# Moving thirteen units of the conditioning product from the input projection to the recurrent mixer's inverse

## The chip, the cores and the metric

The kernel runs on one core of one Trainium2 chip. The metric is the device time of one execution in microseconds (us); the kernel before has 1648.09 as the median of three runs (1645.93 to 1649.53).

## What is computed

One inference step of a two-layer decoder for 256 prompt tokens and 8 sample tokens (264 columns). Every sub-layer's norm is shifted, scaled and gated by numbers that come from the conditioning vector of its sequence (9 sequences). Layer 0 has one input projection for a short convolution (mixer A) and RWKV-7 time mixing (mixer B); then come a mixture of experts, a gMLP layer and a second mixture of experts.

```python
def modulation(c, w_mod, b_mod):
    m = jax.nn.silu(c) @ w_mod + b_mod
    return jnp.split(m[:, None, :], 6, axis=-1)
...
    for layer in range(DEPTH):
        sh1, sc1, g1, sh2, sc2, g2 = modulation(c, w['w_mod'][layer], w['b_mod'][layer])
        h = rmsnorm(x, ng[0]) * (1.0 + sc1) + sh1
        if layer % 2 == 0:
            y, nc, ns, nw = mixer_ab(h, conv_st[i], shift_st[i], wkv_st[i], w, i)
...
        x = x + g1 * rmsnorm(y, ng[1])
        h = rmsnorm(x, ng[2]) * (1.0 + sc2) + sh2
        f = moe(h, ...)
        x = x + g2 * rmsnorm(f, ng[3])
```

Only shift and scale of layer 0's first norm are needed before the input projection. The other ten of the twelve vectors are needed later: layer 0's first gate after the mixer, all others after that.

## The kernel before

The five engines' programs are written by hand, each in its own function, and meet at semaphores. Data lies with channels on the 128 partitions and the 264 tokens in the free dimension.

**The conditioning product.** `w_mod` is cut into 48 units of 1 MB. Eight units make a group, and six groups the two layers. A unit is four matmuls of 32 columns on 512 (`mod_units`, L662), which PE can run side by side, and eight units add up in one PSUM bank: bank 6 for even groups, bank 7 for odd ones. When a group is complete, DVE folds it (`mod_group`, L1432): it waits for `mod_mm`, transposes the bank, adds the bias and puts the result into `mod`. PE may start group g only when group g-2 is folded (`mod_row`).

**The load ring.** SP loads the weights of the mixers and of the conditioning in one fixed order, `mix_units` (L383), through a ring of five slots (`MSLOTS`). `mix_load(n)` first waits until load n-5 has been used. The order is that of the use on PE: eight units, then each of the 13 projection weights (256 columns each) followed by the units that `MOD_AT` gives it, then the remaining units, then the output weights. Among the loads stand constants, small vectors and the recurrent states (L461 to L468).

**The projection on PE** (L720) has 26 positions, one per tile of 128 columns, each of eight matmuls, two tiles per load. After every second tile come the units of that slot:

```python
                if pos % 2:
                    mod_units(MOD_AT[pos // 2], MOD_AT[pos // 2 + 1])
                beside_projection(pos)
```

`beside_projection` puts small products of mixer B between the tiles: transposes of the last tokens after position 14, the lora products after 16, 17 and 18, the key norm after 20, the bonus after 22. ACT copies each tile out of PSUM. After 14 tiles DVE mixes each token with the one before it (L1457 to L1461, signal `mixed`), ACT makes tanh and sigmoid of it (`lora_in`), and PE's lora product after position 16 waits for these and for DVE's copy of the last tokens (`tail_sb`). On DVE the fold of group 1 (L1453) stands ahead of that mixing, in program order.

**The recurrent part on PE** (L735 on): products of the sample tokens, transposes, two units, token transposes, two units, Gram products, two units, and then the inverse of a triangular matrix in levels k = 1 to 5. A level is `level_z` for two halves t (with a Gram product for later beside it in levels 1 to 3), two units (levels 1 to 4) and `level_d` for both halves. Between z and d and between levels DVE masks and subtracts out of PSUM. A product of a level is 16 matmuls of 64x64.

POOL meanwhile updates the sample tokens' states: it writes three vectors to DRAM, reads them back repeated over the partitions (`spread`, L553, six transfers of 256 KB, twice), works on the state in two halves and stores it.

Of the kernel before, what the change touches and what calls it, by code (L numbers as in the profile page):

```python
# [54 lines left out]
PROJ_TILE = [2 * u + i for u in PROJ_ORDER for i in range(2)]  # L55
MOD_PART = 2 * DT
NMOD = 6 * DT
MOD_AT = [8, 10, 12, 14, 16, 18, 20, 22, 24, 26, 28, 30, 32, 34]
NPAIR = NE // 2
EBODY = 4  # L60
NTURN = NPAIR // EBODY
# [105 lines left out]
def build(nc, ins, outs):  # L167
# [12 lines left out]
    with ExitStack() as ctx:  # L180
# [149 lines left out]
        S = {}  # L330
# [54 lines left out]
        def mod_loads(a, b):  # L385
            for u in range(a, b):
                mod_unit.append(len(mix_units))
                mix_units.append(("mod", w_mod[u], 4))

        mod_loads(0, MOD_AT[0])  # L390
        for u in range(PROJT // 2):
            proj_unit.append(len(mix_units))
            mix_units.append(("proj", ab_w_in[PROJ_ORDER[u]], DT))
            mod_loads(MOD_AT[u], MOD_AT[u + 1])
        mod_loads(MOD_AT[-1], NMOD)
        U_ABO = len(mix_units)
# [9 lines left out]
        N0 = len(mix_units)  # L406
# [9 lines left out]
        def mix_view(n):  # L416
            return ring[:, n % MSLOTS, :].rearrange("p (a n) -> p a n", a=mix_units[n][2])
# [9 lines left out]
        def _(sp):  # L427
            def load(dst, src, s):
                sp.dma_start(dst, src).then_inc(S[s], 16)
# [21 lines left out]
            def mix_load(n):  # L451
                if n >= MSLOTS:
                    wait_used(n - MSLOTS)
                sp.dma_start(ring[:, n % MSLOTS, :], mix_units[n][1]).then_inc(mload[n % MSLOTS], 16)
# [7 lines left out]
            for n in range(13, 16):  # L462
                mix_load(n)
            load(small[:, V_ROUTER:NSMALL], small_v[:, V_ROUTER:NSMALL], "small2_in")
            for n in range(16, 34):
                mix_load(n)
            load(ring[:, 11, :], state_cols, "swkv_in")
            load(ring[:, 6, :], state_rows, "swkv_in")  # L468
            for n in range(34, N0 - 2):
                mix_load(n)  # L470


# [168 lines left out]
        def _(pe):  # L641
# [6 lines left out]
            def arrived(n):  # L648
                pe.wait_ge(mload[n % MSLOTS], 16 * (n // MSLOTS + 1))
# [12 lines left out]
            def mod_units(a, b):  # L662

                for u in range(a, b):
                    g, c = u // DT, u % DT
                    arrived(mod_unit[u])
                    if c == 0 and g >= 2:
                        pe.wait_ge(S["mod_row"], g - 1)
                    w = mix_view(mod_unit[u])
                    for j in range(4):  # L670
                        last = mm(psum[32 * j:32 * j + 32, 6 + g % 2, :], cT[:, c, :], w[:, j, :], c == 0, c == DT - 1)
                    last.then_inc(S["mod_mm"], 1)
# [4 lines left out]
            sum_squares(0)  # L677
            mod_units(2, MOD_AT[0])
            pe.wait_ge(S["sd_ready"], 1)
# [40 lines left out]
            for pos in range(PROJT):  # L720
                m, n = PROJ_TILE[pos], proj_unit[pos // 2]
# [8 lines left out]
# [3 lines that stand above are left out]
# [12 lines left out]
                       proj[64 * o:64 * o + 64, 4 + q:21 + q:16, NPR + b])  # L745
            mm(psum[:, 4, 0:2 * QT * NSA], blk, s_prod.rearrange("p a n -> p (a n)")).then_inc(S["samp_mm"], 1)

            pe.wait_ge(S["mod_row"], 4)
            pe.wait_ge(S["tail_ready"], 1)
            for q in range(QT):  # L750
                last = tr(psum[0:10, 7, q * P:(q + 1) * P], conv_in[:, 8 + q, NPR - 2:T])
            last.then_inc(S["tail_tr"], 1)
            mod_units(34, 36)

            pe.wait_ge(S["svec_sb"], 1)
            pe.wait_ge(S["samp_sb"], 1)
# [4 lines left out]
                        last = tr(psum[:, 3 * t + v, q * P:(q + 1) * P], src[:, q, t * P:(t + 1) * P])  # L761
            last.then_inc(S["tok_tr"], 1)
            pe.wait_ge(S["tail_sb"], 2)
            mod_units(36, 38)
            pe.wait_ge(S["ops_ready"], 1)
            pe.wait_ge(S["tok_sb"], 2)

# [45 lines left out]
                for q in range(QT):  # L813
                    last = tr(psum[:, 4 + t, q * P:(q + 1) * P], A_[:, q, t * P:(t + 1) * P])
            last.then_inc(S["atok_tr"], 1)
            mod_units(38, 40)

            for k in range(1, 6):
                for t in range(2):
                    if k == 1:  # L820
                        pe.wait_ge(S["xy0"], t + 1)
                    level_z(t, k)
                    if k <= 2 and t == 0:
                        if k == 1:
                            pe.wait_ge(S["atok_sb"], 1)
                        else:
                            pe.wait_ge(S["gram_sb"], 3)
                        gram(k - 1, 2, 4, 0)
                        gram(k - 1, 3, 4, 256).then_inc(S["gram_mm"], 1)
                    elif k == 3 and t == 0:  # L830
                        pe.wait_ge(S["gram_sb"], 4)
                        gram(0, 4, 4, 0)
                        gram(1, 4, 4, 256).then_inc(S["gram_mm"], 1)
                    elif k == 5:
                        if t == 0:
                            pe.wait_ge(S["gram_sb"], 5)
                        token_blocks(4 + t, t, L2T, Vtok).then_inc(S["rv_mm"], 1)
                if k <= 4:
                    mod_units(38 + 2 * k, 40 + 2 * k)
                for t in range(2):  # L840
                    level_d(t, k)

# [300 lines left out]
            for pos in range(16):  # L1143
                n = U_GMI + pos // 2
# [219 lines left out]
        def _(dve):  # L1364
# [67 lines left out]
            def mod_group(g):  # L1432

                l = g // 3
                dve.wait_ge(S["mod_mm"], DT * (g + 1))
                V.transpose(modT.rearrange("p a c s -> p (a c s)"), psum[:, 6 + g % 2, :]).then_inc(S["mod_row"], 1)  # L1436
                dve.wait_ge(S["mod_row"], g + 1)
                for a in range(2):
                    part = g % 3 * 2 + a
                    m, new, bias = mod[:, l, part], modT[:, a, :, 0:NSEQ], over(b_modT[:, l, part], NSEQ)  # L1440
                    if part % 3 == 0:
                        last = V.tensor_tensor(m, new, bias, ALU.add)
                    else:
                        v(V.scalar_tensor_tensor(m, new, 2.0 - part % 3, bias, ALU.add, ALU.add))
                        last = V.tensor_tensor(m, m, over(ngT[:, l, part // 3 * 2 + part % 3 - 1], NSEQ), ALU.mult)
                    last.then_inc(S["mod_set"], 1)
                dve.wait_ge(S["mod_set"], 2 * (g + 1))
# [16 lines left out]

            dve.wait_ge(S["tail_tr"], 1)
            V.tensor_copy(sh_out, psum[0:NSEQ, 2:6, :].rearrange("p a b -> p (a b)")[:, 0:PB]).then_inc(S["tail_sb"], 1)
            mod_group(2)


            dve.wait_ge(S["lora_sb"], 1)  # L1470
# [38 lines left out]
            dve.wait_ge(S["proj_sb"], PROJT)  # L1509
            V.tensor_tensor(y_a, conv_t, conv_in[:, 4:8, :], ALU.mult).then_inc(S["conv_done"], 1)  # L1510
            dve.wait_ge(S["conv_done"], 1)
            mod_group(3)

            dve.wait_ge(S["exp_ready"], 1)
            pr = slice(0, NPR)
# [29 lines left out]
                last = V.tensor_copy(PC[:, c, :], cs[:, :, c * CH + CH - 1])  # L1545
            last.then_inc(S["ops_ready"], 1)
            dve.wait_ge(S["ops_ready"], 1)
            dve.wait_ge(S["shift_out"], 48)
            dve.wait_ge(S["tok_tr"], 1)
            for t in range(2):  # L1550
# [77 lines left out]
            for k in range(1, 6):  # L1628
                for t in range(2):
                    level_z(t, k)  # L1630
                    if k <= 2 and t == 0:
                        gram_masks(2 + k, ((L2T[:, k - 1], 0, C_UPS), (R1T[:, k - 1], 256, C_UPI)))
                    elif k == 3 and t == 0:
                        gram_masks(5, ((R2T[:, 0], 0, C_UPI), (R2T[:, 1], 256, C_UPI)))
                for t in range(2):
                    level_xy(t, k)
                if k in (1, 4):
                    mod_group(4 + k // 4)
            chunk_values(0)
            for c in range(NCH):  # L1640
                chunk_state(c)
# [205 lines left out]
```

## Time and profile before

| | us |
|---|---|
| median of three runs | 1648.09 |
| the profiled execution, device time | 1648.78 |
| its span | 1646.7 |
| PE busy in the span | 1533.0 (93%) |
| DVE busy | 602.1 (37%) |
| ACT busy | 307.7 (19%) |
| POOL busy | 116.6 (7%) |

The profile shows one execution. PE is TensorE with its matmuls, PEld its weight loads, DVE VectorE, ACT ScalarE, POOL GpSimd and SP the engine that issues the weight loads. Position 0 of the projection starts at 34.9 us, the sample products of the recurrent part at 169.3, level 1 of the inverse at 189.3; by 400 us the kernel is in the first expert loop. The mean share of the DMA engines is 75.2% for SP's queue and 4.9% for POOL's. A timeline row has start, duration, engine, line, operation, tiles, and in brackets the idle time of the engine ahead of it with what ended it. A mean over the span says little here, since the two expert loops take most of it; what counts is the stretch from 30 to 250 us.

### The profile page before, as it was taken

To read this page: it belongs to the slowest core of one execution; us is meant where nothing else is said; L and a number is where in the kernel's file an instruction comes from. 1 tells how busy PE (TensorE), PEld (TensorE's weight loads), DVE (VectorE), ACT (ScalarE), POOL (GpSimd) and SP (SyncE) were. 2 spreads that over 40 slices of the span, in tenths; PEclk is the share of its full clock that TensorE was granted. 3 is DMA by queue.
4 is the path that set the end of the run, shared out by engine and by line. 5 is a ranking of instruction groups with operands and counts; after the bars stand their busy time and mean duration, and the time that the engine had idled before them with its cause. 6 is when DMAs were issued, how large, how long until landed. Compare 5 with 4: busy or idle time off the path is not lost.

```text
span 1646.7 us, 29097 instructions
## 1 busy us (share of the span) xinstructions
PE 1533.0 (93%) x10971; PEld 1080.4 (66%) x10971; DVE 602.1 (37%) x1552; ACT 307.7 (19%) x609; POOL 116.6 (7%) x123
## 2 busy tenths in 40 slices
PE   5999878799999999999998799799999999999994
PEld 2667557586666666666766688676666666667662
DVE  2046554343333333333334222523333333333333
ACT  1012002321111111111111321321111111111112
POOL 0000260010000000000000000000000000000000
PEclk8999898989999999999999899799999999999997
DMA  9897873338999999999993631369999999999941
GB/s 386 334 367 293 292 254 127 159 121 350 399 396 404 412 400 401 410 407 398 394 400 147 260 129 69 108 236 411 394 407 406 408 411 401 409 403 407 394 180 27
DMA packets 81444, 523.21 MB, mean 318 GB/s; under 512 B 14298, under 2 KB 14426, under 8 KB 21104
## 3 DMA queue, kind: packets, MB, share of 16 engines
q1 hardware_dynamic: 68400, 495.12, 75.2%
q0 software_dynamic: 12992, 27.35, 4.9%
q8 instruction: 39, 0.64, 0.2%
q14 instruction: 13, 0.11, 0.0%
HBM read 537.18 MB, written 4.74 MB: 329 GB/s over the span
## 4 chain that ended last, share of the span: by engine, by line
PE 92%; DVE 3%; ACT 2%; issue 2%; DMA 1%; SPq 0%; POOL 0%; DVEq 0%; ACTq 0%
PE psum L643 85%; PE psum L646 7%; DMA ring<-in_w_mod 1%; ACT arena L1174 1%; ACT L1174 1%; DVE arena L1416 1%; DVE hT L1401 0%; ACT rstd L1174 0%; DVE hT L1407 0%; DVE hT L1408 0%; DVE xT L1421 0%; ACT ring L1174 0%; DVE arena L1646 0%; DVE ring L1436 0%; DVE arena L1770 0%
## 5 line engine op out<-in xcount | busy, mean ns | idle before, releaser
L643 PE MATMUL psum<-ring,arena 128*64 128x256 f32 (+2 forms) x5552 | 705.3, 410 | 2.3 <-ACT arena L1174 2.3
L643 PEld LDWEIGHTS psum<-ring,arena 128*64 128x64 f32 (+1 forms) x5552 | 369.3, 138 | 294.6 <-issue 158.7
L1174 ACT ACTIVATE arena<-psum 128x512 f32<-128x512 f32 (+4 forms) x468 | 216.4, 497 | 1064.6 <-PE psum L643 539.8
L643 PE MATMUL psum<-arena 128*128 128x264 f32 (+2 forms) x2096 | 321.8, 323 | 14.6 <-issue 12.2
L643 PEld LDWEIGHTS psum<-arena 128*128 128x128 f32 (+1 forms) x2096 | 298.1, 238 | 48.7 <-issue 46.2
L1743 DVE TENSOR_TENSOR arena<-arena,psum 128x264 f32<-128x264 f32 x528 | 224.7, 429 | 46.6 <-PE psum L643 26.6
L643 PE MATMUL psum<-hT,ring 128*128 128x264 f32 x928 | 218.6, 395 | 13.2 <-DVE hT L1401 11.4
L643 PEld LDWEIGHTS psum<-hT,ring 128*128 128x128 f32 x928 | 179.0, 195 | 55.3 <-issue 17.7
L1770 DVE COPY arena<-psum 128x512 f32<-128x512 f32 x64 | 44.3, 692 | 274.6 <-PE psum L643 274.6
L603 POOL DMA_INDIRECT arena<-h_rows,slot_idx x68 | 67.5, 993 | 996.6 <-DVE slot_idx L1732 939.9
L646 PEld LDWEIGHTS psum<-K,arena 128*128 128x128 f32 (+3 forms) x937 | 106.9, 147 | 35.8 <-issue 31.6
L646 PE MATMUL psum<-K,arena 128*128 128x128 f32 (+3 forms) x937 | 122.9, 270 | 4.5 <-DVE side_mem L1523 2.3
L1729 DVE CUSTOM_DVE_ANT_0 arena<-arena,K 128x264 f32<-128x264 f32 x68 | 29.4, 433 | 196.2 <-ACT arena L1174 196.2
L1766 DVE SCALAR_TENSOR_TENSOR arena<-arena,psum 128x256 f32<-128x256 f32 x64 | 30.7, 480 | 163.8 <-PE psum L643 163.8
L643 PE MATMUL psum<-ring 128*32 128x512 f32 (+1 forms) x448 | 58.2, 616 | 17.0 <-DMA ring<-in_w_mod 14.7
L643 PE MATMUL psum<-arena,ring 64*64 64x64 f32 (+2 forms) x576 | 60.7, 281 | 4.6 <-DVE hT L1623 2.8
L643 PEld LDWEIGHTS psum<-arena,ring 64*64 64x64 f32 (+1 forms) x576 | 54.0, 180 | 10.6 <-issue 3.2
L643 PE MATMUL psum<-hT,K 128*128 128x264 f32 x120 | 36.8, 471 | 22.1 <-ACT hT L1174 18.4
L643 PEld LDWEIGHTS psum<-hT,K 128*128 128x128 f32 x120 | 27.7, 236 | 31.8 <-ACT hT L1174 19.7
L643 PEld LDWEIGHTS psum<-ring 128*32 128x32 f32 (+1 forms) x448 | 13.2, 119 | 44.3 <-issue 33.4
L1724 DVE TENSOR_TENSOR arena<-K,arena 88x384 f32<-88x384 f32 x68 | 37.0, 545 | 11.5 <-ACT arena L1174 9.2
L1174 ACT ACT_TABLE_LOAD x30 | 38.5, 1283 | 2.0 <-DVE ring L1426 1.3
(189 smaller groups left out, 464.8 us busy)
## 6 DMA issues: line engine op xcount, KB each, us to landing
ring<-in_moe_w_gate SPq DMA_DIRECT2D x128, 1024.0 KB, 9.3
ring<-in_moe_w_up SPq DMA_DIRECT2D x128, 1024.0 KB, 10.7
ring<-in_moe_w_down SPq DMA_DIRECT2D x128, 1024.0 KB, 7.6
ring<-in_w_mod SPq DMA_DIRECT2D x48, 1024.0 KB, 8.9
ring<-in_ab_w_in SPq DMA_DIRECT2D x13, 1024.0 KB, 7.7
ring<-in_gm_w_in SPq DMA_DIRECT2D x8, 1024.0 KB, 6.9
ring<-in_ab_w_out SPq DMA_DIRECT2D x4, 1024.0 KB, 6.1
ring<-in_gm_w_out SPq DMA_DIRECT2D x4, 1024.0 KB, 4.8
```

Source lines behind the costliest of these rows:

```text
L603: pool.indirect_dma_start(xg[jj % 2], None, h_rows[l], bass.IndirectOffsetOnAxis(slot_idx[:, jj:jj + 1], 0), bounds_check=T - 1, oob_is_er ...
L643: return nc.tensor.matmul(out, lhsT, rhs, start=start, stop=stop)
L646: return nc.tensor.transpose(out, in_, ident[0:in_.shape[0], 0:in_.shape[0]])
L1174: return nc.scalar.activation(out, in_, func, **kw)
L1416: v(V.tensor_tensor(y, y, wide(), ALU.mult))
L1724: V.tensor_tensor(slotsel[0:TR], iota, over(p, CAP), ALU.is_equal).then_inc(S["sel"], 1)
L1729: V.tensor_tensor_reduce(sel_tok, selT[jj], K[:, C_IOTA:C_IOTA + T], 1.0, float(NO_ROW), ALU.mult, ALU.add, idxf[:, jj:jj + 1]).then_inc(S ...
L1743: V.tensor_tensor(yacc[:, c, :], yacc[:, c, :], psum[:, back_bank(c), 0:T], ALU.add).then_inc(S["cb_add"], 1)
L1766: V.scalar_tensor_tensor(ghid, gsil, wt[:, b:b + 1], psum[:, 1, 0:DE], ALU.mult, ALU.mult).then_inc(S["ghid"], 1)
L1770: V.tensor_copy(gout[:, 512:D], psum[:, 3, :]).then_inc(S["os_b"], 1)
```

## The change

`MOD_AT` gives each projection weight one unit instead of two. Thirteen units leave the projection. In the recurrent part 3 stand before the token transposes, 5 before the Gram products, 4 before level 1, 4 each in levels 1 to 3 and 3 in level 4, where everywhere 2 stood. The folds of groups 2 to 5 move on DVE, and SP's loads are in the new order, with the states behind load 26 instead of load 33.

```diff
-MOD_AT = [8, 10, 12, 14, 16, 18, 20, 22, 24, 26, 28, 30, 32, 34]
+MOD_AT = list(range(8, 22))
...
-            for n in range(16, 34):
+            for n in range(16, 27):
                 mix_load(n)
             load(ring[:, 11, :], state_cols, "swkv_in")
             load(ring[:, 6, :], state_rows, "swkv_in")
-            for n in range(34, N0 - 2):
+            for n in range(27, N0 - 2):
                 mix_load(n)
...
-            pe.wait_ge(S["mod_row"], 4)
+            pe.wait_ge(S["mod_row"], 2)
             pe.wait_ge(S["tail_ready"], 1)
...
-            mod_units(34, 36)
+            mod_units(21, 24)
...
-            mod_units(36, 38)
+            mod_units(24, 29)
...
-            mod_units(38, 40)
+            mod_units(29, 33)
...
                 if k <= 4:
-                    mod_units(38 + 2 * k, 40 + 2 * k)
+                    mod_units(29 + 4 * k, min(33 + 4 * k, NMOD))
...
             V.tensor_copy(sh_out, psum[0:NSEQ, 2:6, :].rearrange("p a b -> p (a b)")[:, 0:PB]).then_inc(S["tail_sb"], 1)
-            mod_group(2)
...
             dve.wait_ge(S["conv_done"], 1)
-            mod_group(3)
...
             dve.wait_ge(S["ops_ready"], 1)
+            mod_group(2)
...
-                if k in (1, 4):
-                    mod_group(4 + k // 4)
+                if k in (1, 3, 4):
+                    mod_group({1: 3, 3: 4, 4: 5}[k])
```

Three places show the order. The first is PE around position 16 of the projection in the changed kernel, from position 14 on. `ring 32x512` are a unit's matmuls, `hT,ring 128x264` a tile's, `K,arena 9x128` the transposes of the last tokens and `arena,small` the lora product.

```order
L643 MATMUL psum<-hT,ring 128x264 [waits proj_sb,mload2]
L643 MATMUL psum<-hT,ring 128x264 x7
L646 MATMUL psum<-K,arena 9x128 [waits proj_sb,const2_in]
L646 MATMUL psum<-K,arena 9x128 x13
L643 MATMUL psum<-hT,ring 128x264 [waits proj_sb]
L643 MATMUL psum<-hT,ring 128x264 x7
L643 MATMUL psum<-ring 32x512 [waits mload3]
L643 MATMUL psum<-ring 32x512 x3
L643 MATMUL psum<-hT,ring 128x264 [waits proj_sb,mload4]
L643 MATMUL psum<-hT,ring 128x264 x7
L643 MATMUL psum<-arena,small 128x264 [waits tail_sb,lora_in,small2_in]
```

Before, the same tiles had two units in each slot, and the sixteenth unit stood behind position 7. Now it stands behind position 15, one tile ahead of the lora product. The second place is DVE from the fold of group 1 to the mixing and the copy of the last tokens, in both kernels:

```order
L1436 STREAM_TRANSPOSE ring<-psum 128x512
L1444 SCALAR_TENSOR_TENSOR mod<-ring,small 128x72
L1445 TENSOR_TENSOR mod<-mod,small 128x72
L1442 TENSOR_TENSOR mod<-ring,small 128x72
L1457 TENSOR_TENSOR arena<-arena 128x14x255
L1458 TENSOR_SCALAR arena<-arena 128x14
L1459 TENSOR_TENSOR arena<-small,arena 128x14x8
L1461 SCALAR_TENSOR_TENSOR arena<-arena,small 128x264 x14
L1466 COPY ring<-psum 9x1792
```

Nothing moved in these rows, but the first of them waits for sixteen units, and those are done later in the program. The third place is PE from the transposes behind the sample products (`K,ring 10x128`) over the token transposes (`K,arena`) to the Gram products, as a difference; a unit is four matmuls.

```order
 L646 MATMUL psum<-K,ring 10x128 x4
-L643 MATMUL psum<-ring 32x512 x8
+L643 MATMUL psum<-ring 32x512 x12
 L646 MATMUL psum<-K,arena 128x128 x24
-L643 MATMUL psum<-ring 32x512 x8
+L643 MATMUL psum<-ring 32x512 x20
 L643 MATMUL psum<-arena,ring 64x64 x16
 L643 MATMUL psum<-ring,arena 64x64 x16
```

Three units stand where two stood (12 matmuls for 8), and five where two stood (20 for 8). The later slots go from 8 matmuls to 16, the last to 12.

## Rows read from the trace of the kernel before

**Rows 1.** Timeline of PE, projection: start, duration, operation, records, idle time ahead

```profile
34.90 9.13 PE L643 MATMUL psum<-hT,ring 128*128 128x264 f32 x32 [4.77 <-DVE hT L1401]
...
43.97 1.92 PE L643 MATMUL psum<-ring 128*32 128x512 f32 x16
45.82 7.39 PE L643 MATMUL psum<-hT,ring 128*128 128x264 f32 x32
...
99.00 1.92 PE L643 MATMUL psum<-ring 128*32 128x512 f32 x16
...
115.31 2.04 PE L643 MATMUL psum<-arena,small 64*128 64x264 f32 x8
...
139.49 1.94 PE L643 MATMUL psum<-arena,K 128*128 128x264 f32 x8
```

**Rows 2.** Timeline of DVE, the same stretch

```profile
73.47 0.72 DVE L1436 STREAM_TRANSPOSE ring<-psum 128x512 f32<-128x512 f32 x1 [38.67 <-PE psum L643]
...
74.64 0.23 DVE L1442 TENSOR_TENSOR mod<-ring,small 128x72 f32<-128x72 f32 x1
...
99.62 3.88 DVE L1457 TENSOR_TENSOR arena<-arena 128x3570 f32<-128x3570 f32 x1 [24.76 <-ACT arena L1174]
...
142.55 0.71 DVE L1489 TENSOR_SCALAR arena<-arena 128x1056 f32<-128x1056 f32 x1 [10.06 <-ACT arena L1174]
...
165.64 1.26 DVE L1510 TENSOR_TENSOR hT<-ring 128x1056 f32<-128x1056 f32 x1 [2.60 <-ACT ring L1174]
```

**Rows 3.** Timeline of ACT, last step of the lora inputs

```profile
111.81 0.42 ACT L1174 ACTIVATE arena<-arena 128x264 f32<-128x264 f32 x1
```

**Rows 4.** Waits of PE, 165 to 275 us: total, times, longest

```profile
PE psum L643 <- issue: 14.5, 7, 3.7
```

**Rows 5.** Timeline of PE, recurrent part

```profile
169.25 0.49 PE L646 MATMUL psum<-K,arena 128*32 128x128 f32 x3 [2.28 <-DVE side_mem L1523]
...
176.46 2.88 PE L643 MATMUL psum<-ring 128*32 128x512 f32 x16
...
199.60 1.92 PE L643 MATMUL psum<-ring 128*32 128x512 f32 x14 [2.29 <-issue]
201.45 3.59 PE L643 MATMUL psum<-arena 64*64 64x64 f32 x114
205.81 1.44 PE L643 MATMUL psum<-arena 64*64 64x64 f32 x43 [0.77 <-issue]
...
212.29 3.41 PE L643 MATMUL psum<-ring 128*32 128x512 f32 x16
...
226.55 3.43 PE L643 MATMUL psum<-ring 128*32 128x512 f32 x16
...
236.33 1.92 PE L643 MATMUL psum<-ring 128*32 128x512 f32 x16
```

**Rows 6.** DMA view, 184 to 200 us: queue, packets, MB, share

```profile
q1 hardware_dynamic: 461, 3.40, 71.9%
q0 software_dynamic: 386, 1.24, 27.9%
q8 instruction: 2, 0.03, 1.0%
```

**Rows 7.** Stretch 20 to 40 us: PE, PEld, DVE, ACT, POOL, clock, DMA share, GB/s

```profile
20.00:40.00 20.00, 11.15 (x51) 4.85 (x48) 6.72 (x15) 0.58 (x2) 0.00 (x0) 0.66 1.01 421
```

**Rows 8.** Tile `in_w_mod`, loads issued 178 to 191 us

```profile
DMA to landing us min/median/max: 5.3/14.3/17.0
```

**Rows 9.** DMA view, 216 to 228 us

```profile
q1 hardware_dynamic: 287, 2.10, 56.8%
q0 software_dynamic: 461, 1.40, 36.6%
```

**Rows 10.** Timeline of POOL: first state product, second spread

```profile
200.51 2.35 POOL L569 TENSOR_TENSOR ring<-ring 128x1024 f32<-128x1024 f32 x1 [18.86 <-DMA ring<-vec_scratch]
...
211.97 1.08 POOL L558 DMA_DIRECT2D ring<-vec_scratch  x2 [0.29 <-POOL ring L573]
```

## The prediction

> Unit means one of the 48 loads of `w_mod`, position one of the 26 column tiles of the input projection, both counted from 0. Times in microseconds (us) are those of the profiled execution before: span 1646.7, device time 1648.78, which is 0.69 above the median of the runs, 1648.09. A measurement of this kernel can tell about 0.2%, 3.3 us, from no change.
>
> **What bounds the kernel now.** I read PE's timeline first. In the projection it is closed: eight matmuls twice, then two units, without idle time [rows 1]. A unit costs there (45.82 - 43.97) / 2 = 0.93, so the thirteen that leave are worth 12.0 if PE alone sets this stage. Does it? DVE's timeline [rows 2] says that DVE waits for PE's side, in three places: before the fold of group 1 (38.67), for the key norm (10.06) and for the last tiles (2.60). But one order on DVE matters: the fold of group 1 (73.47) stands ahead of the token mixing (99.62), and PE's lora product (115.31) waits for what ACT makes of that mixing [rows 3].
>
> In the recurrent part the view of waits names no engine: 14.5 us of PE's idle time in seven gaps end by "issue" [rows 4]. The timeline shows what they are [rows 5]: from the gap before 199.60 to that before 205.81 PE runs 14 + 114 = 128 matmul records, each with a weight load: 256 instructions between two gaps. The DMA view of 184 to 200 has an instruction queue that brought 0.03 MB in two packets [rows 6]. So I read these gaps as PE waiting for its own code, a block at a time. Units have few instructions and long matmuls, so a unit in the right place hides part of such a gap.
>
> The third thing is the load stream. Alone, the DMA engines move 421 GB/s [rows 7]; a unit of 1.05 MB takes 2.49. Beside POOL's transfer of the sample vectors (`spread`) the loads get 3.40 MB in 16 us [rows 6], 4.93 a unit, and units asked for at that time took 14.3 (median) to land [rows 8]. Beside the second `spread` and the state stores they got 2.10 MB in 12 us [rows 9], 5.99 a unit. Before the change this hurts nobody, since ten units are left after the spread begins.
>
> **The change, part by part.**
>
> *Projection.* Six units go before position 13 is done: 99.00 - 6 x 0.93 = 93.4. The mixing could start then, but the fold of group 1 needs 16 units, and the sixteenth now stands behind position 15, not behind position 7. From 99.00 to 115.31 PE ran four units, positions 14 to 16 and the small transposes, 16.31; with two units 14.46. So position 16 ends at 107.9, and the sixteenth unit, one tile (7.39 / 2 = 3.70) earlier, at 104.2. DVE's fold takes 1.40 (73.47 to 74.87), the mixing starts at 105.7 in place of 99.62, and ACT is done at 112.23 + 6.1 = 118.3. PE waits from 107.9 to 118.4 and starts the lora product 3.1 later than before. Everything behind it on PE waits too. After its idle 4.77 before 34.90 the first pair of tiles took 9.13 in place of 7.39 [rows 1], with a granted clock of 0.66 on the mean of 20 to 40 [rows 7], so partly at 1.2 GHz; I charge that 1.74 again: +4.8. Then two slots with one unit less (-1.85) to the key-norm product at 139.49: +3.0, and two more to the last tile: +1.1. DVE's chain from 142.55 ends 3.0 later, at 166.0, before the last tile's copy (165.64 + 1.1). Behind that copy the fold of group 3 is gone (-1.40). The sample stage, 169.25 before, starts 0.3 earlier. **Of 12.0 us 0.3 are left.** Bounds: -2.0 if the clock does not fall, +1.5 if it stays low for twice as long.
>
> *Folds on DVE.* Group 2 now stands before the value copy, groups 3 and 4 behind levels 1 and 3. Each is 1.40, and the units behind which PE runs (at least 2.8 a level) cover it; if not, 1.40 is added each time. The state matrices are asked for a few us earlier, behind position 13 as before: nothing.
>
> *The units before level 1.* There stand 3 + 5 + 4 = 12 units where 6 stood. The ring holds five, 21 to 25, so unit 26 is asked for when unit 21 is done, near 177.6 (176.46 - 0.3 + half of 2.88), and lands after 5.3, the shortest of [rows 8], at 182.9. Now the stream is the clock. Until POOL has its first spread, 200.5 [rows 10], 17.6 us at 4.93 bring 3.57 units. Until the second is issued at 212.0, 11.5 us at 2.49 bring 4.62. The second spread and the state stores behind it (six transfers of 256 KB and four of 128 KB, 2.1 MB) at 1.40 MB per 12 us [rows 9] last about 18 us more; there the loads get one unit in 4.93 to 5.99: 3.3 units. So at 230 the stream stands 11.49 units behind unit 26, and unit 40, the last of level 2, lands 2.51 x 2.49 later at 236.2; PE is done with it at 237.1. Before, level 2's units were done at 212.29 + 3.41 = 215.70 [rows 5]. **+21.4**. PE cannot be what is late there: unit 36 lands at 221.9, and from the end of one level's units to the next PE took 226.55 - 215.70 = 10.85, code gap included, which gives 233.7.
>
> *Levels 3 and 4.* By then the ring is full again. Three units more, two at 0.93 to 1.71 (3.41 / 2, the slow pair) and one at 0.93: +3.4. The two in level 3 can lie over part of that level's gap, 3.7 at most; half of that: -1.9.
>
> The sum is 21.4 + 3.4 - 1.9 = 22.9; the 0.3 is in it, as an earlier start of the stream. 1648.78 + 22.9 = 1671.7, on the scale of the median **1671**. Nothing later changes: output weights, expert loads and the loops follow 22.9 later.
>
> The Trainium skill ("DMA: Bandwidth & Descriptors", Specifications) limits a core's transfers from HBM to about 358 GB/s. By that, an estimate, a unit takes 2.9 alone, and the seven that come alone cost 3 us more: 1674. The row has 421 GB/s [rows 7], so I keep 2.49.
>
> The skill ("Runtime: NRT & Kernel Launch", Instruction fetch mechanics) says that code comes in blocks of 256 instructions and that crossing a boundary is mostly hidden. The spacing of 256 agrees with the rows; that it is hidden does not, with 14.5 us of gaps. By the rule there is no gap for a unit to lie over, and the sum would be 1673.
>
> Both ends of what the trace does not show, the stream with thirteen units more: if POOL takes nothing from it, unit 40 lands at 182.9 + 14 x 2.49 = 217.8 and PE's own work decides (next part); if every unit until 233 needs 5.99, it lands some 5 later. I took the measured shares, since the spread runs over the same 20 us.
>
> **The rivals.**
>
> *PE's own time is the price.* If the loads keep up, PE still runs 12.0 to 22 us of units (0.93 or 1.71 each) among the levels, less what lies over the gaps, about half of 14.5: +5 to +12, 1653 to 1660. For it: beside the second spread the engines were not quite full (56.8 and 36.6% [rows 9]). Against: units asked for beside the first took up to 17.0 [rows 8].
>
> *The gaps swallow the units (faster).* If every unit is in place when PE asks for it, and lies over a code gap, 12.0 of units replace up to 14.5 of gaps, and with the -2.0 of the projection the kernel gains 4: 1644. It decides at level 2: unit 40 must have landed by 216. Against it: the stream needs 217.8 even alone, and the gaps follow the count of instructions, not the units.
>
> *Code comes later still.* With the DMA engines full for 50 us, the blocks come later too; if the seven gaps last 3.7 each instead of 2.1 on the mean, 11 us more: 1682.
>
> *Nothing comes of it.* The thirteen units are moved and each hides as well as before, 1648. It needs PE's wait at position 16 and the full stream to be wrong at once.
>
> **How the numbers follow.** Forecast (1660 to 1680) 0.62, PE's own time 0.18, code later 0.12, gaps swallow the units 0.04, nothing 0.04. Slower is the sum of the first three, 0.92. The range goes from the middle of the second case to just beyond the third, 1656 to 1684.
>
> **What the profile after would show.** Right: the mixing at L1457 starts near 106 with a long wait for PE ahead of it in the fold; PE idle near 10 us before the lora product, ended by ACT or DVE; the sample stage at about 169; among the twelve units and in level 2, waits of PE for `ring<-in_w_mod`, more than 15 us in all, where there are none now; level 4's units end near 260 in place of 238. Wrong: projection ends near 157; or units between the levels start without waiting for DMA; or "issue" falls by ten and nothing takes its place.

## The result and the profile after

The changed kernel takes **1676.56 us** (median of four runs, 1674.12 to 1677.06), the kernel before in the same comparison 1647.01. The ratio is 1.0176, with a 95% interval of 1.0157 to 1.0194: 29 us slower, between 26 and 32. The profiled execution took 1676.96, with a span of 1674.9 in place of 1646.7, so the two profiles differ by 28.2.

PE's timeline after, around the lora product (start, duration, operation, records, idle time ahead and what ended it; compare [rows 1]):

```profile
104.26 3.83 PE L643 MATMUL psum<-hT,ring 128*128 128x264 f32 x16
118.10 3.85 PE L643 MATMUL psum<-arena,small 64*128 64x264 f32 x8 [10.02 <-ACT arena L1174]
121.89 6.11 PE L643 MATMUL psum<-hT,ring 128*128 128x264 f32 x16
...
171.27 0.49 PE L646 MATMUL psum<-K,arena 128*32 128x128 f32 x3 [1.71 <-DVE side_mem L1521]
```

DVE's timeline, the fold of group 1 and the mixing (compare [rows 2]):

```profile
104.39 0.72 DVE L1436 STREAM_TRANSPOSE ring<-psum 128x512 f32<-128x512 f32 x1 [69.75 <-PE psum L643]
...
105.83 3.88 DVE L1457 TENSOR_TENSOR arena<-arena 128x3570 f32<-128x3570 f32 x1
```

And the stretch 112 to 127 us (PE, PEld, DVE, ACT, POOL busy, granted clock, DMA share, GB/s):

```profile
112.00:127.00 15.00, 8.90 (x21) 6.51 (x22) 9.11 (x27) 4.00 (x8) 1.05 (x2) 0.54 0.03 5
```

In the kernel before the same stretch, and the tile behind the lora product, read:

```profile
112.00:127.00 15.00, 15.00 (x74) 10.59 (x73) 9.05 (x27) 4.21 (x11) 0.95 (x2) 1.00 0.91 360
```

```profile
117.28 3.83 PE L643 MATMUL psum<-hT,ring 128*128 128x264 f32 x16
```

The fold waits for PE until 104.39, the mixing starts at 105.83 in place of 99.62, and PE stands idle for 10.02 ahead of the lora product. The granted clock of 112 to 127 us is 0.54 in place of 1.00, so mostly the lower level of 1.2 GHz: the lora product takes 3.85 in place of 2.04, the next tile 6.11 in place of 3.83. The DMA engines move 5 GB/s meanwhile, because the ring is full and PE empties no slot. The sample stage starts 2.0 *later* than before, though thirteen units have left the projection.

PE's waits between the sample stage and the group norm, 165 to 305 us (total, times, longest; before, there was no wait for a unit, and 14.5 of issue [rows 4]):

```profile
PE psum L643 <- DMA ring<-in_w_mod: 16.4, 6, 6.8
PE psum L643 <- issue: 8.2, 5, 3.4
```

PE's timeline in the recurrent part (compare [rows 5]):

```profile
194.57 1.94 PE L643 MATMUL psum<-ring 128*32 128x512 f32 x8 [6.81 <-DMA ring<-in_w_mod]
199.92 1.94 PE L643 MATMUL psum<-ring 128*32 128x512 f32 x8 [3.41 <-DMA ring<-in_w_mod]
...
222.43 1.07 PE L643 MATMUL psum<-ring 128*32 128x512 f32 x8 [1.86 <-DMA ring<-in_w_mod]
...
231.60 0.27 PE L643 MATMUL psum<-arena 64*64 64x64 f32 x2 [3.41 <-issue]
...
241.59 1.07 PE L643 MATMUL psum<-ring 128*32 128x512 f32 x8 [2.48 <-DMA ring<-in_w_mod]
...
264.89 2.78 PE L643 MATMUL psum<-ring 128*32 128x512 f32 x24
...
300.22 3.89 PE L643 MATMUL psum<-hT,K 128*128 128x264 f32 x8 [0.68 <-ACT arena L1174]
```

The DMA view of 184 to 200 us (queue, packets, MB, share; compare [rows 6]):

```profile
q1 hardware_dynamic: 400, 2.91, 65.6%
q0 software_dynamic: 473, 1.55, 36.3%
```

Units 27 and 28 (194.57, 199.92), unit 36 (222.43) and unit 40 (241.59) are multiplied as they land. From 184 to 200 us the DMA engines are full, and 2.91 MB in 16 us is a unit in 5.77. Level 2's units are done at 242.7 in place of 215.7, level 4's at 267.7 in place of 238.3. The first product of the group norm (`hT,K`) starts at 300.22; before it started at 271.56, as this row of the kernel before shows:

```profile
271.56 3.89 PE L643 MATMUL psum<-hT,K 128*128 128x264 f32 x8 [0.68 <-ACT arena L1174]
```

So +2.0 is there at the sample stage, +26.6 more arise between it and the group norm, and what follows adds nothing (-0.4). The experiments take these two apart. I call the time from the sample stage's first row (`K,arena 128*32`) to the group norm's first row **the stretch**; it is 271.56 - 169.25 = 102.3 before and 300.22 - 171.27 = 128.9 after.

### The profile page after: what moved, and what is told of

It reads as the page before. It is cut to its first block, busy times and chain, and to the rows that moved or that the text cites. A ratio compares the mean times of both kernels' runs of the same rounds, so it can differ in the third digit from the quotient of the medians.

```text
span 1674.9 us, 29096 instructions
## 1 busy us (share of the span) xinstructions
PE 1540.2 (92%) x10971; PEld 1083.8 (65%) x10971; DVE 603.2 (36%) x1552; ACT 307.5 (18%) x609; POOL 117.3 (7%) x123
## 4 chain that ended last, share of the span: by engine, by line
PE 89%; DVE 4%; DMA 3%; ACT 2%; issue 1%; SPq 0%; POOL 0%; DVEq 0%; ACTq 0%
PE psum L643 82%; PE psum L646 7%; DMA ring<-in_w_mod 3%; ACT L1174 1%; ACT arena L1174 1%; DVE arena L1416 1%; DVE hT L1401 0%; ACT rstd L1174 0%; DVE arena L1461 0%; DVE arena L1457 0%; DVE hT L1407 0%; DVE hT L1408 0%; DVE arena L1571 0%; DVE xT L1421 0%; DVE arena L1645 0%
## 5 line engine op out<-in xcount | busy, mean ns | idle before, releaser
L643 PE MATMUL psum<-arena 128*128 128x264 f32 (+2 forms) x2096 | 322.9, 326 | 12.6 <-issue 8.2
L1742 DVE TENSOR_TENSOR arena<-arena,psum 128x264 f32<-128x264 f32 x528 | 224.7, 429 | 46.7 <-PE psum L643 26.6
L643 PE MATMUL psum<-hT,ring 128*128 128x264 f32 x928 | 219.8, 396 | 13.2 <-DVE hT L1401 11.5
L643 PEld LDWEIGHTS psum<-hT,ring 128*128 128x128 f32 x928 | 179.9, 196 | 55.9 <-issue 18.9
L643 PEld LDWEIGHTS psum<-ring 128*32 128x32 f32 (+1 forms) x448 | 12.6, 122 | 62.1 <-DMA ring<-in_w_mod 33.8
```

What stands on the lines that cost most here:

```text
L643: return nc.tensor.matmul(out, lhsT, rhs, start=start, stop=stop)
L1742: V.tensor_tensor(yacc[:, c, :], yacc[:, c, :], psum[:, back_bank(c), 0:T], ALU.add).then_inc(S["cb_add"], 1)
```

## The experiments

Theory A: the late fold of group 1 throws the projection's gain away. Theory B: the stream of loads, starved by POOL's transfers, is the price between the levels. The main rival is that PE's own time for the units is. In the edited kernels line numbers are shifted by a few lines.

### The fold behind the mixing

```diff
-            mod_group(1)
             dve.wait_ge(S["const2_in"], 16)
...
             V.tensor_copy(sh_out, ...).then_inc(S["tail_sb"], 1)
+            mod_group(1)
```

> The change, with the fold of group 1 on DVE put behind the token mixing and the copy of the tail, so that the mixing waits for position 13 alone. Theory A (the late fold throws away what the projection gained): the mixing starts near 94, PE's wait of 10.0 us before the lora product is gone, the sample stage starts at 157 to 161 in place of 171.3, and the kernel takes 10 to 14 us less than the change: 1663 to 1667. Rival (the stream of loads alone sets the end of the levels, whatever the projection does): the sample stage starts 12 us earlier and the levels' units end no more than 3 us earlier, 1673 to 1677.

Measured: 1661.24 us, ratio to the kernel before 1.0089 (1.0069 to 1.0109). DVE's and PE's timeline:

```profile
93.59 3.88 DVE L1456 TENSOR_TENSOR arena<-arena 128x3570 f32<-128x3570 f32 x1 [59.60 <-ACT arena L1174]
```

```profile
156.66 0.49 PE L646 MATMUL psum<-K,arena 128*32 128x128 f32 x3 [1.71 <-DVE side_mem L1521]
```

The wait of 10.02 is gone, the sample stage starts 14.6 earlier than in the change and 12.6 earlier than before, and the kernel gains 14 to 15 (by the ratios or by the medians). The group norm starts at 282.76, so the stretch shrinks only to 126.1: theory A holds, the rival does not, and the price of the levels is another one, which moves along with whatever starts it.

### The late fold alone, in the kernel before

```diff
+            dve.wait_ge(S["mod_mm"], 24)
             mod_group(1)
```

> The kernel before, with the fold of group 1 made to wait for unit 23 (position 15), the place at which the change has its sixteenth unit; nothing else is changed. Theory A: the mixing starts near 110 in place of 99.6, PE waits 7 to 9 us before the lora product at position 16 and runs at half clock behind it, the sample stage starts at 176 to 181 in place of 169.25, and the kernel takes 7 to 12 us more than before: 1654 to 1659. Rival (the delay is absorbed by slack in DVE and ACT before the sample stage): 1647 to 1650.

Measured: 1661.05 us, 1.0082 (1.0065 to 1.0098).

```profile
124.41 3.86 PE L643 MATMUL psum<-arena,small 64*128 64x264 f32 x8 [10.02 <-ACT arena L1174]
128.20 6.08 PE L643 MATMUL psum<-hT,ring 128*128 128x264 f32 x16
```

The same idle time and the same slow lora product and tile. The sample stage starts at 182.41, 13.2 later than before, and the stretch is 100.8. Nothing absorbs the delay: the lora product starts 9.1 later than before, and it and the next tile lose another 4.1. I had expected 7 to 12 for the kernel, and it is 13: the mixing starts at 112.14 where I had 110, and PE waits 10.02 where I had 7 to 9.

### POOL's transfers behind the units

```diff
             pool.wait_ge(S["svec_out"], 16)
+            pool.wait_ge(S["mod_mm"], NMOD)
             spread(0)
```

> The change, with POOL's transfers of the sample vectors and what hangs on them held back until the 48 units are done. Theory B (the stream of units is starved by POOL's transfers): units take about 2.5 us each, unit 40 lands at 217 to 224 in place of 241.5, PE's waits for units between the sample stage and the end of level 4 fall from 16.4 us to under 5, and the kernel takes 1652 to 1662. Rival 1 (PE's own time for the units is the price): nothing falls by more than 4 us, 1673 to 1677. Rival 2 (code comes late): the issue gaps shrink and the waits for units stay, 1668 to 1674.

Measured: 1669.76 us, 1.0139 (1.0122 to 1.0156). The mechanism is as theory B has it, the time is not. The DMA view of 191 to 222 us:

```profile
DMA packets 1785, 13.04 MB, mean 421 GB/s; under 512 B 197, under 2 KB 197, under 8 KB 197
```

The loads get everything, 421 GB/s as in [rows 7], and PE's waits for units fall from 16.4 to 7.4 (I had expected under 5). Level 4's units are done at 251.5, 16.2 earlier than in the change. But from there to the group norm (290.58) it takes 39.1, in the change 32.6. POOL's work now lies over the chunks. Its first half of arithmetic runs from 269.52 to 280.78, and beside it one DVE operation for which PE waits is slow:

```profile
275.56 1.03 DVE L1612 TENSOR_TENSOR arena<-arena,side_mem 128x256 f32<-128x256 f32 x1
279.39 1.67 DVE L1612 TENSOR_TENSOR arena<-arena,side_mem 128x256 f32<-128x256 f32 x1
286.49 0.42 DVE L1612 TENSOR_TENSOR arena<-arena,side_mem 128x256 f32<-128x256 f32 x1
```

PE waits 1.9 for it, and behind that the clock is at the lower level:

```profile
282.00:295.00 13.00, 9.86 (x89) 8.06 (x86) 5.62 (x11) 2.26 (x3) 9.31 (x12) 0.50 0.65 163
```

POOL's work was not removed, only moved, and it slows what it is moved beside. The time falls into the range of rival 2, but by another cause: PE's issue gaps did not shrink (10.5, in the change 8.2).

### Thirteen units not loaded

```diff
             for u in range(a, b):
+                if u > 21 and u % 2 == 0:
+                    mod_unit.append(len(mix_units) - 1)
+                    continue
                 mod_unit.append(len(mix_units))
...
-                    sp.wait_ge(S["mod_mm"], mod_unit.index(n) + 1)
+                    sp.wait_ge(S["mod_mm"], NMOD - mod_unit[::-1].index(n))
```

> The change, with thirteen of the last 27 units (22, 24, ... 46) not loaded: PE multiplies their predecessor's weights a second time in their place, so all matmuls, folds and waits on PE stay and 13.6 MB of loads go; the conditioning's values of those units are left out. POOL's transfers stay where they were. Theory B (the stream of loads is the price): waits for units fall under 4 us in sum, and the kernel takes 1652 to 1660. Rival (PE's own time is the price): 1670 to 1677.

Measured: 2193.01 us as a whole, which says nothing here: the left-out values change the routing of the experts, and PE's costliest group of matmuls has 8112 records in place of 5552. I had overlooked that when I gave a time of the kernel; only the stretch counts. It is 281.63 - 171.74 = 109.9. PE's waits in it:

```profile
PE psum L646 <- issue: 7.4, 4, 3.7
PE psum L646 <- DVE arena L1574: 4.6, 2, 3.0
```

No wait for a unit is left. With all the matmuls and folds and without the thirteen loads, 19.0 of the 26.6 are gone. The other 7.6 are not PE's own work alone: 4.6 us of PE's waits are for DVE, whose masks ran here beside POOL's first half of arithmetic (194.72 to 207.25):

```profile
194.06 0.69 DVE L1572 TENSOR_TENSOR arena<-psum,K 128x512 f32<-128x512 f32 x1
194.78 2.86 DVE L1573 TENSOR_TENSOR arena<-K,arena 128x512 f32<-128x512 f32 x1
197.57 2.38 DVE L1574 TENSOR_TENSOR arena<-K,arena 128x512 f32<-128x512 f32 x1
```

In the run below that also holds POOL back, this wait is gone.

### POOL's transfers behind the chunks: the change, the change with the early fold, the kernel before, the change without thirteen loads

The edit is one wait, in four kernels (the second also has the fold behind the mixing, the fourth also leaves the loads of the thirteen units out, as above):

```diff
             pool.wait_ge(S["svec_out"], 16)
+            pool.wait_ge(S["wkv_sb"], 1)
             spread(0)
```

> The change, with POOL's transfers of the sample vectors and what hangs on them held back until the recurrent mixer's state has been copied out (behind the chunks, some 30 us later than in the run that held them back until unit 48). Theory B (the transfers starve the stream of units; held back only to unit 48 they slowed the chunks in its place): level 4's units end near 251 as in that run, the chunks take what they take in the change, and the kernel takes 14 to 18 us less than the change: 1658 to 1663. Rival (the 7 us that the earlier run gained are all that the transfers cost): 1668 to 1671. Second rival (the later start of the expert loads costs what is gained): level 4's units end near 251 and the kernel takes 1665 to 1677.

> Both edits on the change: the fold of group 1 behind the mixing, and POOL's transfers behind the chunks. If the lost gain of the projection (15 us) and the starved stream (14 to 18 us) add up, what is left is PE's own time for thirteen units between the levels, about 8 us, against the 12.6 us that the projection is shorter: 1642 to 1648, within 5 us of the kernel before on either side. If they are one and the same wait, the kernel stays at 1656 to 1662.

> The control: the kernel before, with POOL's transfers held back behind the chunks in the same way. Theory B (before the change the transfers hurt nobody): 1644 to 1650, no change. Rival (PE's code comes late because of these transfers): PE's issue gaps between the sample stage and level 4 fall from 14.5 us to under 10, and the kernel takes 1637 to 1643.

> The change with thirteen units not loaded (as in the earlier run, with the same values left out) and POOL's transfers behind the chunks. Only the stretch from the sample stage to the group norm's first product counts, since the left-out values change the routing behind it: 102.3 us before, 94.2 before with POOL's transfers behind, 113.1 in the change with POOL's transfers behind, 109.9 with thirteen units not loaded. Theory: what is left with neither is PE's own time for thirteen units, 6 to 12 us over the 94.2: 100 to 106. Rival (PE's waits for units in the run with POOL's transfers behind were harmless, since PE would have waited there for something else): 111 to 113.

Measured: the change 1667.62 us, 1.0111 (1.0089 to 1.0132); with the early fold 1653.2, 1.0021 (1.0010 to 1.0032); the kernel before 1647.87, 0.9994 (0.9978 to 1.0010). The first two are slower than their theories had it (1658 to 1663, 1642 to 1648); the third is in its range, but not for the reason given, as its stretch shows. The fourth is one execution and counts by its stretch alone. The stretches, each the difference of the two rows named above:

| | POOL's transfers in place | behind the chunks |
|---|---|---|
| before | 102.3 | 94.2 |
| change, thirteen not loaded | 109.9 | 100.1 |
| change | 128.9 | 113.1 |

Kernels that are alike in the stretch differ by up to 2.7 from one profiled execution to another (94.2, 94.6, 96.9 in three with the units as before and POOL behind). Read with that in mind, the right column shows PE's own time for thirteen units, 5.9, and the price of their loads, 13.0; in the left column the 7.6 also hold the 4.6 of waits for DVE, and the 19.0 what POOL takes from the loads. The columns differ by POOL's work, 8.1 even in the kernel before and 15.8 in the change. So, as far as these parts add up, the loads cost 13.0 of the 26.6 without any help of POOL, PE 5.9, and only 7.7 (15.8 - 8.1) come from POOL in its old place: theory B named the right stream, but the starving is the smaller part of its price. For the first two together, 18.9, a second pair of kernels below gives 14.8. The change with POOL behind shows the 13.0 at work, with PE's waits and the stretch 192 to 222 us:

```profile
PE psum L644 <- DMA ring<-in_w_mod: 6.3, 4, 2.2
```

```profile
192.00:222.00 30.00, 24.89 (x596) 16.21 (x596) 14.23 (x25) 1.02 (x1) 0.00 (x0) 0.89 1.01 419
```

The DMA engines are full with loads alone, PE still waits for them, and the granted clock is 0.89, where it is 1.00 in the same stretch without the thirteen loads.

The 8.1 speak against my theory: POOL did hurt somebody. PE's waits in the kernel before with the transfers behind, 169 to 265 us:

```profile
PE psum L644 <- issue: 9.1, 5, 2.7
```

In place of 14.5 [rows 4], so 5.4 of the 8.1 are shorter issue gaps; two more kernels with POOL behind have 8.5 and 9.2. I read this as code that comes sooner when POOL's transfers are out of the way. The edit moves POOL's arithmetic as well, and the two were not taken apart. In the kernel before this arithmetic does slow DVE's fold in level 1 (one operation takes 2.38 in place of 0.23), but between the first row of the sample stage and the chunks PE never waits more than 0.5 at a time for another engine.

Little of this reached the end. In that kernel the group norm starts 7.7 earlier than before, the output product only 5.9, and the end 1.6 in the profile. DVE's gating and POOL's arithmetic there:

```profile
277.28 1.04 DVE L1660 TENSOR_TENSOR hT<-hT,arena 128x528 f32<-128x528 f32 x1 [5.67 <-ACT arena L1175]
278.36 2.73 DVE L1661 TENSOR_TENSOR hT<-hT,arena 128x528 f32<-128x528 f32 x1
281.01 2.40 DVE L1660 TENSOR_TENSOR hT<-hT,arena 128x528 f32<-128x528 f32 x1
```

```profile
280.60 2.25 POOL L573 TENSOR_TENSOR ring<-ring,side_mem 128x1024 f32<-128x1024 f32 x1
```

The same operations take 0.71 before:

```profile
286.29 0.71 DVE L1660 TENSOR_TENSOR hT<-hT,arena 128x528 f32<-128x528 f32 x1
```

Beside POOL's arithmetic DVE's take up to 2.73. So the rival "the later start of the expert loads" was wrong in its cause: no wait of PE for expert weights appears up to 420 us, but DVE and POOL got in each other's way.

### POOL's arithmetic behind the gating

```diff
+            pool.wait_ge(S["wkv_sb"], 1)
             spread(0)
...
             pool.wait_ge(S["samp_u"], 1)
+            pool.wait_ge(S["yab_ready"], 2)
```

> No change of the conditioning at all: the kernel before, POOL's transfers behind the chunks, and POOL's arithmetic held until DVE has gated the mixer's output. In the run without that last wait the group norm began 7.7 us earlier than before, and 3 to 6 of them were lost again: DVE's four gating operations took 1.0 to 2.7 us in place of 0.7 beside POOL's arithmetic, and PE ran at half clock behind that. Theory: with POOL's arithmetic out of DVE's way the output product starts at 278 to 280 and the kernel takes 1641 to 1646. Rival (what POOL does costs the same wherever it stands): 1646 to 1650.

Measured: 1647.4 us, 0.9996 (0.9984 to 1.0008). The first half of the theory was right: the output product starts at 278.38, 8.8 earlier than before. The time of the kernel lies in the rival's range all the same, for then POOL's second half meets DVE's update of the residual:

```profile
309.73 1.80 DVE L1420 TENSOR_TENSOR arena<-arena,mod 128x64 f32<-128x64 f32 x1
311.57 2.38 DVE L1421 TENSOR_TENSOR xT<-xT,arena 128x64 f32<-128x64 f32 x1
```

```profile
307.56 3.89 POOL L574 TENSOR_TENSOR ring<-ring,side_mem 128x1024 f32<-128x1024 f32 x1
```

Two operations of 64 columns take 1.80 and 2.38, where the run below shows 0.22 for each.

### Two units moved in place of thirteen

On the last kernel, the pair behind position 25 goes to levels 3 and 4.

```diff
-MOD_AT = [8, 10, 12, 14, 16, 18, 20, 22, 24, 26, 28, 30, 32, 34]
+MOD_AT = [8, 10, 12, 14, 16, 18, 20, 22, 24, 26, 28, 30, 32, 32]
...
-                    mod_units(38 + 2 * k, 40 + 2 * k)
+                    mod_units(*((36 + 2 * k, 38 + 2 * k) if k < 3 else (33 + 3 * k, 36 + 3 * k)))
```

> The same, with two units in place of thirteen moved: the pair behind position 25 goes, and levels 3 and 4 have three units each. The ring is full when these are asked for, and level 3 has a code gap of 2.7 us before it. If units in such a place are nearly free, 0.5 to 2 us less than the run without: 1640 to 1645. If each unit costs its 0.93 us wherever it stands, the same time.

Measured: 1650.74 us, 1.0010 (0.9998 to 1.0023), so nothing is gained, and against 0.9996 above a loss is likelier than not (the medians of twelve executions each differ by 3.3, and the stretch is 99.9 in place of 94.6). The timeline shows why the projection gives nothing:

```profile
169.24 0.80 PE L648 MATMUL psum<-K,arena 128*32 128x128 f32 x3 [4.13 <-DVE side_mem L1525]
```

The sample stage starts at 169.24 as before. PE only waits longer, 4.13 in place of 2.28 [rows 5], since DVE's chain sets this start.

### POOL's halves in two buffers, with and without the move

Both halves are read at once, the second into three buffers in ring slots that are free by then, so that POOL's arithmetic runs in one piece. It is done once on the kernel before and once on the change with the early fold.

```diff
+        second = [ring[:, 8 + v // 2, 1024 * (v % 2):1024 * (v % 2) + 1024].rearrange("p (n j) -> p n j", j=HD) for v in range(3)]
...
-                for v, buf in enumerate((w_rows, b_rows, k_rows)):
+                for v, buf in enumerate(second if half else (w_rows, b_rows, k_rows)):
...
+            pool.wait_ge(S["wkv_sb"], 1)
             spread(0)
+            spread(1)
             pool.wait_ge(S["swkv_in"], 32)
             pool.wait_ge(S["samp_u"], 1)
+            pool.wait_ge(S["yab_ready"], 2)
...
-                pool.wait_ge(S["svec_in"], 96 * (half + 1))
+                pool.wait_ge(S["svec_in"], 192)
...
-                if half == 0:
-                    spread(1)
```

> The kernel before, without the conditioning's move. POOL's transfers stand behind the chunks, both halves at once into buffers of their own, and POOL's arithmetic follows the gating in one piece. In the run with the same place but one buffer the output product began 8.8 us earlier than before, and the second half of POOL's arithmetic (300 to 314) then stretched DVE's update of the residual by 5 us. Theory: the arithmetic ends before that update (near 306), so 5 us or more of the 8.8 reach the end: 1638 to 1644. Rival (PE's half clock behind any idle time takes the rest back, as so far): 1645 to 1649.

> The change with the same placing of POOL's work and the fold of group 1 behind the mixing. The sample stage starts near 157 as in the two runs with that fold; between the levels the thirteen units still cost PE's own time (5.9 us without POOL's transfers) and their loads (13.0). If these add up, it is 4 to 7 us slower than the kernel before with the same placing: 1643 to 1650, and moving the units does not pay even with its two hindrances gone. Rival (freed of both, the move pays): faster than the kernel before with the same placing.

Measured: on the kernel before **1639.48 us, 0.9935 (0.9919 to 0.9952)**, faster than both kernels of this study; on the change 1647.22, 0.9984 (0.9973 to 0.9995). Of the first, POOL's last product and DVE's update:

```profile
306.88 2.34 POOL L578 TENSOR_TENSOR ring<-ring 128x1024 f32<-128x1024 f32 x1
```

```profile
309.38 2.36 DVE L1419 TENSOR_TENSOR arena<-arena,rstd 128x2112 f32<-128x2112 f32 x1 [4.34 <-ACT rstd L1177]
311.77 0.22 DVE L1421 TENSOR_TENSOR arena<-arena,mod 128x64 f32<-128x64 f32 x1
312.03 0.22 DVE L1422 TENSOR_TENSOR xT<-xT,arena 128x64 f32<-128x64 f32 x1
```

POOL ends its products at 309.2, just ahead of the update. The profiled execution has a span of 1641.3, 5.4 under that of before, and is the slowest of five; the ratio says 8 to 13 us. With every hindrance that these runs found taken away, the thirteen units between the levels still cost 7.7 us more than in the projection (1647.22 - 1639.48). In the two profiled executions it is 2.6 (spans 1643.9 and 1641.3; the one is 1.4 below its median, the other 3.8 above), and they show where from: the sample stage starts 12.5 earlier (156.98 against 169.46), and the stretch is 14.8 longer (111.7 against 96.9).

## Why the prediction was right, and which of its steps were not

**The sum.** Predicted +22.9, measured +28.2 in the profile and 29 by the ratio. The direction and the two places were right, and so were the causes in the main: the late fold, and a load stream that PE waits for. 1676.56 lies inside 1656 to 1684, 5.6 above the forecast. That the distance is so small is in part luck, as the terms below show.

**"Of 12.0 us 0.3 are left."** The reading of DVE's order was right nearly to the row: mixing 105.7 predicted, 105.83 measured; PE idle from 107.9 to 118.4, measured 10.02 up to 118.10. Moving the fold gives back 14.6 and delaying it in the kernel before costs 13.2, so this is shown. What was mis-sized is the half clock, charged at 1.74 from the first tiles [rows 1]; the lora product and the next tile lost 1.8 + 2.3 = 4.1. That turns the 0.3 into a loss of 2.0, outside the bound of +1.5 that I had given.

**"Unit 40 lands at 236.2."** PE could start it at 241.59, 5.4 later. Hardly any of this was there at unit 36: the prediction has it at 221.9, and PE starts it as it lands at 222.43. Two errors cancel up to there. Unit 26 was asked for at 179.9 in place of 177.6, and the loads beside the first transfers took 5.77 a unit, where I had 4.93 from [rows 6]; but POOL issued its second transfers at 214.22 in place of 212.0, and its queue moved only 0.02 MB between 214 and 218, so the loads had the engines alone for longer. From unit 36 to unit 40 it is 19.2 in place of 14.3, and this 4.9 is the miss. The mis-sized term is the end of the second transfers, put at 230 by the 1.40 MB in 12 us of [rows 9]. POOL's timeline shows 238:

```profile
214.22 1.08 POOL L558 DMA_DIRECT2D ring<-vec_scratch  x2 [0.30 <-POOL ring L573]
...
237.99 2.35 POOL L569 TENSOR_TENSOR ring<-ring 128x1024 f32<-128x1024 f32 x1 [17.88 <-DMA ring<-vec_scratch]
```

The prediction's upper bound on this, 5.99 for every unit until 233 and unit 40 "some 5 later", is added up wrongly: it gives 247, 11 later.

**Levels 3 and 4.** +1.5 predicted; from the end of level 2's units to that of level 4's it is 25.0 in place of 22.6, +2.5. From there to the end of the kernel 1.2 come back.

**"Before the change this hurts nobody."** This step failed. POOL's work in its old place costs it 8.1 in the stretch, 5.4 of them in PE's issue gaps, which I had listed without asking what they depend on. It did not disturb the sum, because POOL's work stands there in both kernels.

**The rivals.** *PE's own time* is real but the smaller part, 5.9 of 26.6, inside the 5 to 12 that I had given it (its own terms give 5 to 15). The prediction let it decide in the case that POOL takes nothing from the stream. That step failed too: with POOL behind the chunks in both, the change is still 18.9 longer than the kernel before, and 13.0 of that go away with the loads. *Code comes later still* did not come true: issue fell from 14.5 to 8.2 although the DMA engines were full for longer. A part of the gaps may be hidden in the waits for units, so this does not show that the code came sooner. *The gaps swallow the units* is half true: thirteen units of 0.93 are 12.0, PE's own price is 5.9, and the gaps shrink by 4.4 (from 9.1 to 4.7 with POOL behind and no unit late). They never pay for all of it.

What stays open is why the issue gaps shrink with POOL's work moved away; the runs show the sum of the gaps and not where a fetch waits. Whether a sixth ring slot would let the idle DMA engines of 112 to 127 us load ahead was not tried, since no slot is free there.

## What to carry to other kernels

Before work is moved out of a stage, look for what else in program order waits for it: here one short fold on DVE, ahead of the mixing, turned a gain of 12.6 into a loss of 2.0. A prefetched weight that hides in a stage where PE sets the pace is not free elsewhere; ask whether the ring and the DMA engines can feed the new place at its rate, and what else moves data there. And a transfer or an arithmetic step that is off the critical path has a price by what it lies beside; placing POOL's work better was worth more than moving the units at all.

## What the runs showed of the hardware

Beside POOL's arithmetic on 128x1024 operands, DVE's TENSOR_TENSOR on 128x528 took up to 2.73 in place of 0.71, on 128x64 up to 2.38 in place of 0.22, and POOL's own product once 3.89 in place of 1.97. The Trainium skill ("SBUF — State Buffer", Who interferes with whom) says that a DVE instruction with both inputs in SBUF contends with a GpSimd instruction that reads SBUF. These operations have both inputs there, and the rows agree. In the run without thirteen loads one chain shows both kinds beside POOL's arithmetic: the masks with one input in PSUM keep 0.67 to 0.69, those with both in SBUF take up to 2.86.

Beside SP's weight loads, POOL's first six transfers of 256 KB take 22 us until its first product in the change (180.02 to 202.06); behind the chunks, in the kernel before, 9.0 (264.41 to 273.42). What POOL takes from the loads, the loads take from POOL.

After 10.0 us without work the granted clock was 0.55 to 0.67 on the mean of the lora product and the tile behind it, in all six kernels with the late fold, and these two lost 3.1 to 4.5 us; in the same part of the kernel before, with PE busy throughout, the clock was 1.00.

PE's issue gaps stand at a fixed count of instructions. From one to the next of the seven in the kernel before, PE runs 127, 128, 128, 256, 384 and 128 matmul records, each with a weight load; with POOL behind the chunks 127, 256, 256 and 512. That is why the text takes these gaps for code; no view names it.
